# A hybrid decoder step on one core: one group of a DeltaNet head moved ahead of two others, fill weights changed, decay masks read by a broadcast

## What was changed

In each DeltaNet head the group `t1` goes ahead of `kt` and `vt`, on TensorE, ScalarE and DVE alike. The weights of `dm` (1.8) and `x5` (1.6) fall back to 1.0. The tile `masks` and the two DVE copies that fill it are gone: the prompt mask is read as a broadcast of the constant `negm` and the sample mask from `negs`, cut to 32 partitions, so that a decay group has three mask matmuls (256, 256 and 32 columns) in place of two (256 and 288). This holds for the DeltaNet heads (8 groups) and the SSD heads (16 groups).

```diff
-         ("kk", "dn_at", 1), ("qk", "dn_qkt", 1), ("kt", "dn_kend", 1), ("vt", "dn_bv", 1), ("t1", "dn_t1", 1)]
+         ("kk", "dn_at", 1), ("qk", "dn_qkt", 1), ("t1", "dn_t1", 1), ("kt", "dn_kend", 1), ("vt", "dn_bv", 1)]
...
-FILL = {... ("dn", "o"): 3.0, ("dn", "dm"): 1.8, ("dn", "kk"): 2.0, ("dn", "x1"): 1.5, ("dn", "x3"): 1.3, ("dn", "x5"): 1.6, ...}
+FILL = {... ("dn", "o"): 3.0, ("dn", "kk"): 2.0, ("dn", "x1"): 1.5, ("dn", "x3"): 1.3, ...}
...
-        masks = sb("masks", [P, CUT + NS], BF16)
...
-        ... negs = ... cb16[:, o16 + 2 * P:o16 + 2 * P + NS]
+        ... negs = ... cb16[0:NS, o16 + 2 * P:o16 + 2 * P + NS]
...
                 all_tokens(W, sel, rows, start=True, stop=False, skip_group_check=True)
-                pe.matmul(W[:, SEQ - CUT:SEQ], ib16, masks[:, 0:CUT], start=False, stop=True, skip_group_check=True)
-                pe.matmul(W[:, SEQ:SEQ + CUT + NS], ib16, masks[:, :], start=False, stop=True,
+                two = negm.unsqueeze(1).broadcast_to([P, 2, P])
+                pe.matmul(W[:, SEQ - CUT:SEQ], ib16, two, start=False, stop=True, skip_group_check=True)
+                pe.matmul(W[:, SEQ:SEQ + CUT], ib16, two, start=False, stop=True, skip_group_check=True)
+                pe.matmul(W[0:NS, SEQ + CUT:SEQ + CUT + NS], ib16[0:NS, 0:NS], negs, start=False, stop=True,
                           skip_group_check=True).then_inc(S["work_ready"], 1)
...
-                W = group(u, "kt")
-                to_token_major(W, k, copies=4).then_inc(S["work_ready"], 1)
-                W = group(u, "vt")
-                to_token_major(W, v).then_inc(S["work_ready"], 1)
                 W = group(u, "t1")
                 pe.wait_ge(S["dn_tt1"], h + 1)
                 for t, j in TILES32:
                     rows, c = slice(32 * j, 32 * j + 32), slice(32 * t, 32 * t + 32)
                     pe.matmul(W[rows, c], TTc[rows, c], ident[rows, rows], start=True, stop=True)
                 pe.transpose(W[0:NS, SEQ:T], TT[0:NS, SEQ:T], ident[0:NS, 0:NS]).then_inc(S["work_ready"], 1)
+                W = group(u, "kt")
+                to_token_major(W, k, copies=4).then_inc(S["work_ready"], 1)
+                W = group(u, "vt")
+                to_token_major(W, v).then_inc(S["work_ready"], 1)
...
-            go(dve.tensor_copy(masks[:, 0:CUT].rearrange("p (i j) -> p i j", i=2), negm.unsqueeze(1).broadcast_to([P, 2, P])))
-            go(dve.tensor_copy(masks[:, CUT:CUT + NS], negs))
```

More of the change, by code:

```diff
@@ L93, in ssd_groups @@
             ("ss", "sp_snew", 1), ("ys", "y_smp", 1 + DN_H + GLA_H), ("i", "sp_i", 1), ("o", "sp_o", 1)] + ([("n", "sp_ln", 1)] if p % 2 else [])
-FILL = {("cd_rows", "eg"): 5.0, (("dn", 0), "ssq"): 11.0, ("bc", "bt"): 4.0, ("dn", "ssq"): 8.0, ("dn", "o"): 3.0, ("dn", "dm"): 1.8, ("dn", "kk"): 2.0, ("dn", "x1"): 1.5, ("dn", "x3"): 1.3, ("dn", "x5"): 1.6, ("gla", "l0"): 2.0, ("gla", "o0"): 2.0, ("gla", "o1"): 1.5, ("gla", "qk"): 2.0, ("ssd", "i"): 1.5, ("ssd", "sP"): 1.5, ("ssd", "n"): 1.3, ("lru", "i"): 1.1}
+FILL = {("cd_rows", "eg"): 5.0, (("dn", 0), "ssq"): 11.0, ("bc", "bt"): 4.0, ("dn", "ssq"): 8.0, ("dn", "o"): 3.0, ("dn", "kk"): 2.0, ("dn", "x1"): 1.5, ("dn", "x3"): 1.3, ("gla", "l0"): 2.0, ("gla", "o0"): 2.0, ("gla", "o1"): 1.5, ("gla", "qk"): 2.0, ("ssd", "i"): 1.5, ("ssd", "sP"): 1.5, ("ssd", "n"): 1.3, ("lru", "i"): 1.1}
 LEAD = {"dn": lambda h: 36 - 2 * max(0, h - 1), "gla": lambda h: (34, 28, 24, 20)[h], "bc": lambda _: 4,
@@ L265, in trunk @@
         o16 = 14 * P
-        ib16, negm, negs = cb16[:, o16:o16 + P], cb16[:, o16 + P:o16 + 2 * P], cb16[:, o16 + 2 * P:o16 + 2 * P + NS]
+        ib16, negm, negs = cb16[:, o16:o16 + P], cb16[:, o16 + P:o16 + 2 * P], cb16[0:NS, o16 + 2 * P:o16 + 2 * P + NS]
         o16 += 2 * P + NS
@@ L1288, in dn @@
                 decays(W, slot(6), h, S["dn_D"])
-                for n in ("kk", "qk", "kt", "vt"):
-                    skip(u, n)
+                skip(u, "kk")
+                skip(u, "qk")
                 W = group(u, "t1")
@@ L1294, in dn @@
                 act.copy(slot(3)[0:NS, SEQ:T], W[0:NS, SEQ:T]).then_inc(S["dn_t1"], 1)
-                for n, _, _ in dn_groups()[10:22]:
+                for n, _, _ in dn_groups()[8:22]:
                     if n != "wk":
@@ L1989, in dn @@
                 dve.tensor_tensor(QKT[0:NS, SEQ:T], W[0:NS, SEQ:T], Dm[0:NS, SEQ:T], ALU.mult).then_inc(S["dn_qkt"], 1)
+                skip(u, "t1")
                 W = group(u, "kt")
@@ L1994, in dn @@
                 by_token(bv, W, 32 + h, done=S["dn_bv"])
-                skip(u, "t1")
                 for l in range(1, 5):
```

## What the kernel has to compute

```python
decay = exp(where(causal, G[..., :, None] - G[..., None, :], -inf))
kk = einsum('bnhid,bnhjd->bnhij', k, k)
A = where(strict, bf[..., :, None] * kk * decay, 0.0)
M = A + eye(C)
rhs = concatenate([bf * v, (bf * exp(G)) * k], axis=-1)
sol = triangular_solve(M, rhs, lower=True)         # u0, wk
qk = einsum('bnhid,bnhjd->bnhij', q, k) * decay
kend = k * exp(G[..., -1:] - G)
```

## Baseline

| what | value |
|---|---|
| median of 3 runs | 2473.12 us (2471.86 to 2474.71) |
| the profiled execution | 2471.86 us, span 2470.1 us |
| granted TensorE clock, mean | 0.991 |
| PE busy | 2400.0 us (97%) |
| DVE busy | 1276.8 us (52%) |
| ScalarE busy | 960.5 us (39%) |
| GpSimd busy | 374.2 us (15%) |

### Its profile

One profiled execution on the slowest core, in us unless ns is written; L12 is line 12 of the kernel. 1 busy time (PEld: TensorE's weight loads), 2 busy tenths in 40 slices (PEclk: granted clock), 3 DMA queues, 4 the chain that ended last, 5 costly groups with the idle time before them and its releaser, 6 DMA issues.

```text
span 2470.1 us, 52896 instructions
## 1 busy us (share of the span) xinstructions
PE 2400.0 (97%) x22855; PEld 2289.7 (93%) x22855; DVE 1276.8 (52%) x2347; ACT 960.5 (39%) x1563; POOL 374.2 (15%) x558
## 2 busy tenths in 40 slices
PE   7999999999999999999999999999999999999996
PEld 7999999889999999889999999988899999999996
DVE  6654655555554564722254466466656662243342
ACT  5423444233443343432242253333445553243332
POOL 3101111110100101111112112122212211111111
PEclk9999999999999999999999999999999999999998
DMA  9333333333433543652233343233323354323232
GB/s 247 93 101 109 113 97 107 90 106 99 119 110 97 159 147 109 193 170 87 85 106 98 113 114 94 72 86 90 89 81 104 94 172 137 89 79 99 78 88 75
DMA packets 375544, 271.32 MB, mean 110 GB/s; under 512 B 24419, under 2 KB 346733, under 8 KB 374800
## 3 DMA queue, kind: packets, MB, share of 16 engines
q1 hardware_dynamic: 341424, 172.53, 25.8%
q0 software_dynamic: 22080, 72.77, 9.2%
q10 hardware_dynamic: 11808, 22.63, 2.6%
HBM read 220.24 MB, written 48.37 MB: 109 GB/s over the span
## 4 chain that ended last, share of the span: by engine, by line
PE 55%; DVE 2%; ACT 1%; issue 0%; DMA 0%; POOL 0%; ACTq 0%; DVEq 0%; POOLq 0%
PE psd L581 48%; PE psw L604 2%; PE psw L603 1%; PE psw L659 0%; PE psw L977 0%; PE psw L681 0%; PE psw L969 0%; PE psw L957 0%; DVE w_lo L1697 0%; PE psw L667 0%; PE psw L673 0%; ACT arena L1256 0%; DMA extra<-yT_scratch 0%; DVE arena L1837 0%; PE psw L609 0%
## 5 line engine op out<-in xcount | busy, mean ns | idle before, releaser
L581 PE MATMUL psd<-xh,w_hi 128*128 128x272 f32 x5056 | 1100.3, 299 | 17.2 <-DVE xl L1757 7.9
L581 PE MATMUL psd<-xh,w_lo 128*128 128x272 f32 x5056 | 1048.5, 289 | 0.0
L581 PE MATMUL psd<-xl,w_hi 128*128 128x272 f32 x5056 | 1046.3, 288 | 0.0
L581 PEld LDWEIGHTS psd<-xh,w_hi 128*128 128x128 f32 x5056 | 796.3, 189 | 68.7 <-issue 38.0
L581 PEld LDWEIGHTS psd<-xl,w_hi 128*128 128x128 f32 x5056 | 797.3, 189 | 0.0
L581 PEld LDWEIGHTS psd<-xh,w_lo 128*128 128x128 f32 x5056 | 793.4, 190 | 0.0
L1697 DVE TENSOR_TENSOR w_lo<-w_raw,w_hi 128x512 fp32r<-128x512 f32 x632 | 437.8, 712 | 368.8 <-ACT w_hi L1142 367.7
L1142 ACT CAST w_hi<-w_raw 128x512 fp32r<-128x512 f32 x632 | 376.9, 615 | 538.7 <-PE psd L581 461.3
L2595 POOL TENSOR_TENSOR states<-states,extra 128x544 f32<-128x544 f32 x59 | 86.6, 1469 | 512.2 <-ACT extra L1197 512.0
L2391 DVE TENSOR_TENSOR extra<-psd,rstd 128x544 f32<-128x544 f32 x32 | 23.2, 724 | 157.5 <-PE psd L581 140.4
L2364 DVE TENSOR_TENSOR arena<-arena,psd 128x544 f32<-128x544 f32 x32 | 23.1, 720 | 133.4 <-PE psd L581 126.8
(11 more groups left out here) (518 smaller groups left out, 2399.6 us busy)
## 6 DMA issues: line engine op xcount, KB each, us to landing
w_raw<-in_ab_w_in_dram SPq DMA_DIRECT2D x224, 256.0 KB, 3.0
w_raw<-in_cd_w_in_dram SPq DMA_DIRECT2D x148, 256.0 KB, 3.0
w_raw<-in_ple_w_gate_dram SPq DMA_DIRECT2D x128, 256.0 KB, 3.1
w_raw<-in_ab_w_out_dram SPq DMA_DIRECT2D x64, 256.0 KB, 2.9
w_raw<-in_cd_w_out_dram SPq DMA_DIRECT2D x64, 256.0 KB, 3.0
uT_scratch<-mix ACTq DMA_DIRECT2D x53, 272.0 KB, 2.4
hT_scratch<-arena POOLq DMA_DIRECT2D x8, 1088.0 KB, 6.8
arena<-hT_scratch POOLq DMA_DIRECT2D x8, 1088.0 KB, 9.3
```

What stands on the lines that cost most here:

```text
L581: mm = pe.matmul(out[:, D0 + HALF * half:D0 + HALF * (half + 1)], w[:, r, k % QH, :], x[:, k, HALF * half:HALF * (half + 1)], start=(k == ...
```

## On the chip

Change in run time: +0.77%.

The changed kernel takes 2493.81 us (2489.73 to 2494.68, 4 runs) against 2473.12 us: 1.0077 of the time before, 95% interval 1.0065 to 1.0089. That is 20.7 us slower.

A forecast was written before the change was run, and what follows sets the result against it. TensorE, busy 2400.0 of 2470.1 us, was taken to set the end. Terms of +4, +3.5, +4 and +2.4 us less about 1.5 gave +12, taken as 11: 2484 us, range 2473 to 2491 us.

The forecast's parts named there:

- the three waits that it named: DeltaNet heads, TensorE: more waiting at t1 (+4 us), at dm (+3.5 us) and at x5 (+4 us).
- the weight of dm: DeltaNet heads: dm at weight 1 comes one slice earlier and waits for ScalarE's read of gbc; +3.5 us.
- the third mask matmul: 24 decay groups: one more 32-row matmul and a change of tile shape, estimated 0.1 us each; +2.4 us.
- 1 us was taken off the sum: Whole sum: +12 us taken as 11, since moved waits partly absorb each other.
- The reorder: DeltaNet heads: t1 would wait about 1.05 us per head for the DVE chain, some 9 us replacing 5; +4 us.
- x5's weight: DeltaNet heads: x5 keeps one slice ahead where it had two, waiting 0.7 us in about six heads; +4 us.
- The credit for moved slices: Later groups of the DeltaNet heads: slices moved there should close about 1.5 us of scattered waits.

## Review

### Why the prediction had the direction and half the size

**Measured.** The change made the kernel 20.7 us slower (2493.81 against 2473.12 us, 1.0065 to 1.0089 of the time); the forecast was 2484 us in a range of 2473 to 2491 us. The direction was right, and so were the three waits that it named. The size was not, and the measured time lies above the range. The steps that failed are two terms of the sum, the weight of dm at 3.5 us where it took 6.5, and the third mask matmul at 2.4 us where the traces give 5.4; x5 was 1.7 us short, and 1 us was taken off the sum without a row for it.

**Main cause.** Dense slices that covered two waits in each DeltaNet head were taken away or moved to where no wait was, while t1 was moved to a place where its input isn't ready. TensorE's waits in the heads rose from 9.9 to 23.2 us: 8.1 us at t1, 6.8 at dm, 4.7 at x5, 1.2 in x6, against 5.1 at vt and t1, 1.5 at gbc and dm, and 0.6 at y5 before. With the reorder and the weights together, masks as before, the kernel was 12.1 us slower (8.2 to 16.6), which shows this share in the measured time. The masks give most of the rest: with them alone it was 4.5 us slower (2.0 to 7.2). The two add up to 16.6 us; the 4 us missing to 20.7 lie within the two intervals.

**The reorder: right.** The forecast said that t1, reached two slices behind qk, would wait about 1.05 us a head for the DVE chain that follows kk, some 9 us in all in place of 5. (Its own terms, six heads at 1.05 us and two at 1.8, make 9.9 us, not 9.) The trace after has 1.02 us in six heads, 1.76 us in one and 0.26 us in the first, 8.1 us in all, and the wait at vt nearly gone. Over kt, vt and t1 together TensorE spent 3.4 us more; the forecast was 4. Alone the reorder made the kernel 11.5 us slower: with the old weights one slice fewer stands ahead of t1, and it waits 12.9 us. So the forecast rightly took reorder and weights together.

**dm's weight: right mechanism, the term that was mis-sized.** The forecast gave it 3.5 us, about 0.6 us in six heads. dm waits for ScalarE to have read gbc, the end of a fixed chain with two table loads. Net of the masks and of the 1.3 us that gbc gives back, it took 6.5 us over eight heads. In the head used for the estimate the idle time went from 0.29 us at gbc and 0.30 us at dm to 1.60 us at dm, and dm started 7.84 us after the first group of the head in both traces: ScalarE set that time, and the slice that was taken away became idle time in full. Over the eight heads dm's wait for ScalarE rose from 0.3 to 6.8 us, seven times between 0.33 and 1.79 us. With dm's weight alone dropped, dm waited as long (6.7 us), but shorter waits, at vt above all, gave much of it back, and the kernel was only 1.7 us slower (0.2 us faster to 4.5 us slower). In the full change vt's wait had gone with the reorder already, and so could give nothing back.

**x5's weight: right, somewhat small.** The forecast gave 0.7 us in six heads, 4 us. The wait was 0.66 us in seven heads, 4.7 us; with 1.2 us more in x6 behind it and 0.7 us less at y5 the three groups took 5.7 us more. No kernel had this weight alone dropped.

**The masks: wrong by three times a group.** The forecast priced the third matmul and its change of shape at 0.1 us a group, from the 0.11 us by which the next dense pair is longer behind small matmuls. That leaves out the other side: the 32x32 weight load started after 0.21 us in which no weight was loading, in all 24 groups, while the 128x128 load in its place started with the matmul before it and without idle time. A group took 0.31 us more, 7.4 us over 24 groups, of which, with the masks alone changed, some 2.2 us came back in waits behind. With the same three matmuls all on the full 128x128 array a group took 0.11 us more, and the kernel was not measurably slower (1.0001, 0.9991 to 1.0011). So two thirds of what a group costs is the shape, and one third the extra matmul. The Trainium skill, page "TensorEngine Tiling (Array Packing)", section "Key Properties", says that "Mode switching requires drain"; the 0.21 us of idle ahead of the 32x32 load, absent in the 128x128 form, agrees with it.

**The credit for moved slices: small, as said.** 1.5 us of scattered waits were to close. 0.7 us closed at u2; little else. The forecast then took 1 us off its own sum of 12 because moved waits might absorb each other. They do (2.2 us with the masks alone; the two weights alone and the reorder alone cost 12.6 and 11.5 us, and 12.1 us together), but the forecast had counted the slices of the full change, so that this was in its terms already.

**Sum.** Over the groups of the heads the traces give +6.5 us at gbc and dm, +5.7 us at x5 to x6, +3.4 us at kt, vt and t1, +2.3 us for the masks, -0.7 at u2 and -0.5 elsewhere: 16.7 us. The SSD units add 3.1 us of masks. 1.5 us more lie between the groups of the heads, and 2.0 us arose before the first head, where a weight tile landed later (a wait of 5.7 us in place of 2.6). The last 0.9 us of the 24.2 us stand behind the heads. One trace of each kernel doesn't show that the 2.0 us are the change's: in the four kernels with the masks as before and other parts changed, the first head started between 98.4 and 102.7 us, against 101.5 us before and 103.5 us after. What the 1.5 and the 0.9 us are is open. The 24.2 us are the distance of the two profiled executions; that of the medians is 20.7 us.

### What to carry to other kernels

In a program that fills waits with independent work, weights and order are one plan: count the slices between each producer and its consumer after the change, in whole slices, since rounding decides whether one stands there, and price each shortfall by the producer's end. Parts measured alone don't add up: dropping dm's weight alone added 6.5 us at gbc and dm but 3.7 us over all groups of the heads, because waits farther on gave the rest back, which was less so in the full change, where the wait at vt had gone; the reorder and the two weights cost 11.5 and 12.6 us alone and 12.1 us together. And a small matmul on a smaller part of the array, put between full-size ones, was dearer here than the same matmul on the whole array with a zero-padded operand (0.31 against 0.11 us).

### What was not expected of the hardware

A 32-column matmul between 128x128 ones cost 0.11 us when it used all 128 rows and columns, and 0.31 us when it used 32 of each: less work took three times as long. The broadcast operand itself cost next to nothing: 0.29 us for the matmul that reads the constant as a broadcast, 0.28 us for the one that read the tile, and 0.12 us from its start to the next matmul's in both.
